# A hybrid decoder block: an order of work changed in the front, the last expert cut into pieces, and the final normalisation spread over three engines

### What does this kernel compute?

```python
def hybrid_layer(x, ...):                       # x: (1, 256, 2048)
    h = rmsnorm(x, g_norm_mix)
    q, k, v, u = split(h @ w_in)                # 16 query heads, 2 key/value heads, u: 1024 channels
    attn = sliding_window_attention(q, k, v, attn_sinks, rel_bias_table)
    ssm = s5_mixer(u, ..., w_glu, b_glu)        # scan over time, GELU, y * sigmoid(y @ w_glu + b_glu)
    mixed = concat([rmsnorm(attn, g_attn_out), rmsnorm(ssm, g_ssm_out)])
    x = x + mixed @ w_out
    return x + hierarchical_moe(rmsnorm(x, g_norm_ffn), ...)

def hierarchical_moe(h, ...):                   # 4 groups x 8 experts, top 1 group, top 2 experts in it
    ...
    for g in range(4):
        gate = einsum('td,edf->tef', t, w_gate[g])      # 2048 -> 512 for each of the 32 experts
        up = einsum('td,edf->tef', t, w_up[g])
        hid = silu(gate) * up * wgt
        out = out + einsum('tef,efd->td', hid, w_down[g])
    return out

out = rmsnorm(x, g_final)
```

### Which lines change?

Five things are done.

1. **Start of the front.** TensorE computes the first half of piece 1 before the product that spreads the row norms. The keys are computed before `ssm_output(0)`. VectorE takes `u_piece(2)` before `scan(0)`.
2. **Attention and gated linear unit.** TensorE transposes head pair b before it computes the scores of pair b+2. The sigmoid and product steps of the gated unit move one turn later (turns 6 to 9 of the loop, not 5 to 8), and `attn_rows` stands between the sigmoids and what follows them.
3. **Routing.** Fewer filler matmuls (`keep_busy`, 4 and 2, not 6 and 3). Only the first of four row-scale products is made before expert 0's hidden rows; the other three come after its transposes. VectorE computes the indices of the extra blocks before it takes the row scales.
4. **The last expert.** Its gate and up weights come in four pieces of four chunks each, gate and up of a quarter side by side in one slot. Its down weights come in two halves of the output columns.
5. **The end.** The last adds go by column half first, over six PSUM banks. GpSimd multiplies the first 1024 columns by `g_final`, ScalarE scales them by the reciprocal root, and VectorE does both for the other 1024. ScalarE loads the table of the root ahead of the squares.

```diff
@@ sync
+            for q in range(4):
+                sp.wait_ge(consumed, NPRE + RING * (LAST - 1) + q + 1)
+                for m, name in enumerate(("w_gate", "w_up")):
+                    dst = ring[ring_of(q)][:, 2048 * m:2048 * m + 2048].rearrange("p (c n) -> p c n", c=4)
+                    sp.dma_start(dst, a[name].rearrange("e (p c) f -> e p c f", p=P)[LAST, :, 4 * q:4 * q + 4, :]).then_inc(landed[ring_of(q)], 16)
+            for h in range(2):
+                sp.wait_ge(consumed, NPRE + RING * (LAST - 1) + DOWN_A + h + 1)
+                sp.dma_start(slot3(ring_of(DOWN_A + h), 4), a["w_down"].rearrange("e (p c) d -> e p c d", p=P)[LAST, :, :, 1024 * h:1024 * h + 1024]
+                             ).then_inc(landed[ring_of(DOWN_A + h)], 16)
@@ gpsimd
+            pool.wait_ge(gfin_in, 16)
+            for b in range(TB):
+                pool.wait_ge(summed, 8 * nx + (8 * NE + 2 * b + 2))
+                pool.tensor_tensor(result[:, b, 0:1024], x1[:, b, 0:1024], g_fin[:, 0:1024], ALU.mult).then_inc(gained, 1)
@@ scalar, glu_gates and the attention loop
                     nc_s.activation(sgate[c % 2], psum[:, 0, T * (c % 2):T * (c % 2) + T], ACT.Sigmoid, bias=b_glu[:, c:c + 1]).then_inc(glu_sig, 1)
+                attn_rows(rows)
                 for c in (2 * j, 2 * j + 1):
                     y_parts(c)
...
-                if b >= 2:
+                if 2 <= b < 6:
                     attn_rows(b - 2)
+                if b >= 6:
+                    glu_gates(b - 6, b - 2)
...
-                if 5 <= b < 9:
-                    glu_gates(b - 5)
@@ scalar, the end
+            nc_s.activation(stat[:, 26:27], half_pi[:, :], ACT.Sqrt).then_inc(fin_root, 1)
+            for i, (h, b, g) in enumerate(LAST_ROWS):
+                n = 2 * h + g
+                sc.wait_ge(summed, 8 * nx + (8 * NE + i + 1))
+                if i >= 2:
+                    sc.wait_ge(fin_sq, i - 1)
+                nc_s.activation(sel[:, i % 2, :], x1[:, b, 512 * n:512 * n + 512], ACT.Square, accum_out=tok_sq[:, b, n:n + 1]).then_inc(fin_sq, 1)
...
+            for b in range(TB):
+                sc.wait_ge(fin_rstd, b + 1)
+                sc.wait_ge(gained, b + 1)
+                nc_s.activation(result[:, b, 0:1024], result[:, b, 0:1024], ACT.Copy, scale=stat[:, 30 + b:31 + b]).then_inc(fin_first, 1)
@@ vector
+            u_piece(2)
             scan(0)
-            u_piece(2)
             u_piece(3)
...
-            v.wait_ge(scales_mm, 1)
-            nv.tensor_copy(row_scales[:, :, :], psum[:, 2, 0:2 * NE * XM].rearrange("p (m n) -> p m n", n=2 * NE)).then_inc(scales_out, 1)
...
+            v.wait_ge(scales_mm, 1)
+            nv.tensor_copy(row_scales[:, 0, :], psum[:, 2, 0:2 * NE]).then_inc(scales_out, 1)
...
+            for i, (h, b, g) in enumerate(LAST_ROWS):
+                v.wait_ge(comb_mm, 8 * nx + (8 * (NE - 1) + i + 1))
+                xs = x1[:, b, 1024 * h + 512 * g:1024 * h + 512 * g + 512]
+                TT(xs, psum[:, LAST_BANKS[i], :], xs, ALU.add).then_inc(summed, 1)
...
+                STT(result[:, b, 1024:D], x1[:, b, 1024:D], stat[:, 30 + b:31 + b], g_fin[:, 1024:D], ALU.mult, ALU.mult).then_inc(fin_ready, 1)
@@ tensor, the front
             project_first()
+            w = take().rearrange("p (c n) -> p c n", c=DC)
+            column_products(1, w, 0)
...
-            project(1)
+            column_products(1, w, 1)
...
-            ssm_output(0)
-            pe.wait_ge(u_out, 4)
+            pe.wait_ge(u_out, 3)
             w = take().rearrange("p (c n) -> p c n", c=DC)
             keys(w)
+            ssm_output(0)
             ssm_inject(1)
+            pe.wait_ge(u_out, 4)
             values(w)
...
             for b in range(8):
+                attn_transposes(b)
                 if b + 2 < 8:
                     attn_scores(b + 2)
-                attn_transposes(b)
...
-            keep_busy(6)
+            keep_busy(4)
...
-            keep_busy(3)
+            keep_busy(2)
@@ tensor, the last expert
+            def last_expert():
+                pe.wait_ge(hs_ready, LAST)
+                for q in range(4):
+                    w = weights(LAST, q, 16).rearrange("p (m c n) -> p m c n", m=2, c=4)
+                    for c in range(4):
+                        st, sp_ = q == c == 0, q == c == 3
+                        mm(psum[0:64, 0, :], hs[:, 4 * q + c, :], w[:, 0, c, :], start=st, stop=sp_)
+                        last = mm(psum[64:128, 0, :], hs[:, 4 * q + c, :], w[:, 1, c, :], start=st, stop=sp_)
+                    last.then_inc(consumed, 1)
+                    if q == 2:
+                        pe.wait_ge(summed, 8 * LAST)
+                        combine(LAST - 1, 0)
+                combine(LAST - 1, 1, range(3))
+                turn(LAST)
+                combine(LAST - 1, 1, range(3, 4))
+                pe.wait_ge(hid_ready, NE)
+                for h in range(2):
+                    w = weights(LAST, DOWN_A + h).rearrange("p (c n) -> p c n", c=4)
+                    for c in range(4):
+                        for g in range(2):
+                            last = mm(psum[64 * g:64 * g + 64, 2 + h, :], hid[:, c, :], w[:, c, 512 * g:512 * g + 512],
+                                      start=(c == 0), stop=(c == 3))
+                    last.then_inc(consumed, 1)
```

More of the change, by code:

```diff
@@ L249, in hymba_block @@
         y_hi_ready, y_lo_ready, comb_mm, summed = (sem(n) for n in ("y_hi_ready", "y_lo_ready", "comb_mm", "summed"))
-        fin_sq, fin_rt, fin_ready, stored = (sem(n) for n in ("fin_sq", "fin_rt", "fin_ready", "stored"))
+        fin_sq, fin_rt, fin_root, fin_rstd, gained, fin_first, fin_ready, stored = (sem(n) for n in (
+            "fin_sq", "fin_rt", "fin_root", "fin_rstd", "gained", "fin_first", "fin_ready", "stored"))
         counts = view(keep, [NE])
@@ L313, in hymba_block @@
         FIRST, FIRST_SIDE = 0, 1
+        LAST = NE - 1
+        LAST_ROWS = [(h, b, g) for h in range(2) for b in range(TB) for g in range(2)]
+        LAST_BANKS = (4, 5, 6, 7, 0, 1, 4, 5)
         ring_of = lambda k: (PRE + k) % RING
@@ L411, in _ @@
             sp.dma_start(g_fin[:, :], a["g_final"].partition_broadcast(P)).then_inc(gfin_in, 16)
-            with sp.Fori(1, NE - 2) as i:
+            with sp.Fori(1, NE - 3) as i:
                 for k in range(GATE_B, RING):
@@ L426, in _ @@
             for b in range(TB):
-                for h in range(2):
-                    sp.wait_ge(fin_ready, 2 * b + h + 1)
-                    cols = slice(1024 * h, 1024 * h + 1024)
+                for done, cols in ((fin_first, slice(0, 1024)), (fin_ready, slice(1024, D))):
+                    sp.wait_ge(done, b + 1)
                     sp.dma_start(out[P * b:P * (b + 1), cols], result[:, b, cols]).then_inc(stored, 16)
@@ L674, in y_parts, with glu_gates @@
                 nc_s.activation(mix_hi[:, 8 + c, :], gated_y[c % 2], ACT.Copy, scale=g_ssm[:, c:c + 1]).then_inc(y_hi_out, 1)
-            def glu_gates(j):
+            def glu_gates(j, rows):
                 sc.wait_ge(glu_mm, 2 * j + 2)
@@ L756, in _ @@
             scale_at = row_scales.rearrange("p m n -> p (m n)")
-            with sc.Fori(1, NE) as e:
+            with sc.Fori(1, LAST) as e:
                 silu(e, scale_at[0:64, bass.ds(e, 1)])
                 hidden_and_rows(e)
+            silu(LAST, scale_at[0:64, LAST:LAST + 1])
+            sc.wait_ge(hidT_mm, NE)
+            nc_s.copy(hid[:, :, :], psum[:, 1, :].rearrange("p (m t) -> p m t", m=4)[:, :, P - CAP:P]).then_inc(hid_ready, 1)
+            for h in range(2):
+                sc.wait_ge(consumed, RING * LAST + (NPRE + DOWN_A + h + 1))
+                nc_s.copy(y_hi[:, h, :], psum[:, 2 + h, :]).then_inc(y_hi_ready, 1)
             sc.wait_ge(routed, 1)
@@ L1043, in _ @@
                     normalise(b - 1)
+                if b in (1, 3, 5):
+                    q_piece(6 + b // 2)
                 if b == 1:
                     skip(1)
[L1046 to L1048 removed]
+                if b >= 6:
+                    glu_gated(b - 6)
                 if b >= 2:
@@ L1204, in gate, with add_rows @@
                 STT(gated_h[64:128, :], psum[64:128, 0, :], col, gated_h[64:128, :], ALU.mult, ALU.mult).then_inc(gated, 1)
[L1206 to L1211, removed]
+            def add_rows(block_no, b):
+                for n in range(4):
+                    v.wait_ge(comb_mm, 8 * block_no + (4 * b + n + 1))
+                    xs = x1[:, b, 512 * n:512 * n + 512]
+                    TT(xs, psum[:, 4 + n, :], xs, ALU.add).then_inc(summed, 1)
             def places_and_rows(block_no, row):
@@ L1221, in _ @@
             v.nop().then_inc(summed, 8)
+            v.wait_ge(scales_out, 1)
             gate(0, row_scales[64:128, 0, NE:NE + 1])
+            v.wait_ge(scales_mm, 2)
+            nv.tensor_copy(row_scales[:, 1:XM, :], psum[:, 2, 2 * NE:2 * NE * XM].rearrange("p (m n) -> p m n", n=2 * NE)).then_inc(routed, 1)
+            v.wait_ge(routed, 1)
```

(77 more changed lines are left out.)

14 lines of the change are left out of this document (3 added, 11 removed).

### Where does the old version spend its time?

How to read it: one execution, slowest core, us unless ns; L and a number is a source line. 1 busy time by engine, 2 the same in 40 slices (tenths; PEclk the granted TensorE clock), 3 DMA queues, 4 the chain that set the end, 5 groups by cost and what they waited for, 6 DMA issues and landing times.

```text
span 1372.6 us, 15482 instructions
## 1 busy us (share of the span) xinstructions
PE 1234.4 (90%) x5850; PEld 652.5 (48%) x5850; DVE 481.3 (35%) x831; ACT 269.0 (20%) x487; POOL 69.7 (5%) x77
## 2 busy tenths in 40 slices
PE   6999988689998999989988998889898989899886
PEld 6889967578875333333333333333333333333332
DVE  6892623345653222322222322222332222332225
ACT  4664353443423000000000000000000000000002
POOL 3320000000000000000000000000000000000000
PEclk9988999899999999999999999999999999999997
DMA  8230922147366899999999999999999999999992
GB/s 283 96 107 4 181 82 103 62 162 264 141 291 276 364 429 428 429 428 428 428 429 428 429 429 428 429 428 429 429 428 428 429 428 429 429 428 429 428 429 109
DMA packets 62969, 454.26 MB, mean 331 GB/s; under 512 B 5563, under 2 KB 26332, under 8 KB 37724
## 3 DMA queue, kind: packets, MB, share of 16 engines
q1 hardware_dynamic: 61788, 452.88, 80.7%
q10 hardware_dynamic: 1152, 0.98, 0.2%
HBM read 451.35 MB, written 2.49 MB: 331 GB/s over the span
## 4 chain that ended last, share of the span: by engine, by line
PE 45%; DMA 43%; DVE 8%; issue 2%; ACT 1%; SPq 1%; DVEq 0%; ACTq 0%
DMA ring_mem<-in_w_up 42%; PE psum L1592 18%; PE psum L1285 4%; PE psum L1437 3%; PE psum L1480 2%; PE psum L1615 2%; PE psum L1482 2%; PE psum L1481 2%; PE psum L1593 1%; PE psum L1555 1%; SPq L388 1%; PE psum L1353 1%; PE psum L1351 1%; ACT ring_mem L610 1%; PE psum L1352 1%
## 5 line engine op out<-in xcount | busy, mean ns | idle before, releaser
L1592 PE MATMUL psum<-ring_mem,arena 128*64 128x512 f32 x1008 | 462.2, 613 | 62.0 <-DMA ring_mem<-in_w_up 62.0
L1593 PE MATMUL psum<-ring_mem,arena 128*64 128x512 f32 x1008 | 463.3, 615 | 0.0
L1592 PEld LDWEIGHTS psum<-ring_mem,arena 128*64 128x64 f32 x1008 | 138.8, 141 | 357.4 <-issue 357.3
L1615 PE MATMUL psum<-ring_mem,arena 128*64 128x512 f32 x1024 | 238.8, 621 | 0.5 <-issue 0.5
L1204 DVE SCALAR_TENSOR_TENSOR arena<-psum,arena 64x512 f32<-64x512 f32 x32 | 24.2, 757 | 484.8 <-ACT arena L743 484.6
L1211 DVE TENSOR_TENSOR arena<-psum,arena 128x512 f32<-128x512 f32 x256 | 156.0, 682 | 1.9 <-PE psum L1628 0.9
L1615 PEld LDWEIGHTS psum<-ring_mem,arena 128*64 128x64 f32 x1024 | 73.7, 143 | 150.3 <-issue 150.3
L1593 PEld LDWEIGHTS psum<-ring_mem,arena 128*64 128x64 f32 x1008 | 138.8, 141 | 0.0
L743 ACT ACTIVATE arena<-psum,arena 64x512 f32<-64x512 f32 x32 | 21.9, 684 | 484.8 <-PE psum L1593 484.8
L1219 DVE TENSOR_TENSOR y_lo<-psum,y_hi 128x512 fp32r<-128x512 f32 x64 | 41.2, 686 | 186.1 <-ACT y_hi L750 186.1
L1285 PE MATMUL psum<-arena,ring_mem 128*128 128x256 f32 x448 | 103.2, 391 | 0.0
(11 more groups left out here) (323 smaller groups left out, 1053.3 us busy)
## 6 DMA issues: line engine op xcount, KB each, us to landing
ring_mem<-in_w_down SPq DMA_DIRECT2D x64, 2048.0 KB, 18.2
ring_mem<-in_w_gate SPq DMA_DIRECT2D x63, 2048.0 KB, 16.1
ring_mem<-in_w_up SPq DMA_DIRECT2D x63, 2048.0 KB, 20.5
ring_mem<-in_w_in SPq DMA_DIRECT2D x8, 2048.0 KB, 9.3
ring_mem<-in_w_out SPq DMA_DIRECT2D x8, 2048.0 KB, 8.5
arena<-in_x SPq DMA_DIRECT2D x4, 1024.0 KB, 6.0
ring_mem<-in_w_glu SPq DMA_DIRECT2D x2, 2048.0 KB, 7.6
ring_mem<-in_w_in SPq DMA_DIRECT2D x2, 1024.0 KB, 12.5
```

The source lines that it names most:

```text
L1592: g = mm(psum[0:64, 0, :], rows[:, 8 * half + c, :], wg[:, c, :], start=st, stop=sp_)
L1593: u = mm(psum[64:128, 0, :], rows[:, 8 * half + c, :], wu[:, c, :], start=st, stop=sp_)
L1615: last = mm(psum[64 * (n % 2):64 * (n % 2) + 64, 2 + n // 2, :], hid[:, 2 * half + c, :], w[:, c, 512 * n:512 * n + 512], start=(half == 0 ...
```

### What were the times without the change?

| what | us |
|---|---|
| median of 3 runs (lowest, highest) | 1363.61 (1362.33, 1374.37) |
| profiled execution's own time | 1374.26 |
| its span in the trace | 1372.6 |
| TensorE matmul busy | 1234.4 (90%) |
| VectorE busy | 481.3 (35%) |
| ScalarE busy | 269.0 (20%) |
| GpSimd busy | 69.7 (5%) |
| DMA read | 451.35 MB, mean 331 GB/s over the span |

### Did it help?

The edit saved 3.8% of the run time.

The changed kernel took 1317.6 us in the median (four runs, 1314.82 to 1319.54), the kernel before 1368.99 us beside it (four runs, 1362.33 to 1374.43). The ratio of the runs is 0.9615, with a 95% interval from 0.9567 to 0.9662 (the two medians give 0.9625), so the change made the kernel nearly 4% faster. In all sessions the kernel before fell either between 1361.8 and 1366.5 us or between 1374.4 and 1377.0 us, so its median moves between 1363.6 and 1374.6 us from session to session; here two of the four runs lie in each group, and the gain is some 45 us from the one and 57 us from the other. The changed kernel's runs stay within 5 us. The two traced executions have spans of 1372.6 and 1316.1 us, 56.5 us apart; the one of before is a long one.

A forecast was written before the change was run, and what follows sets the result against it. The expert loop was taken as bound by its weight stream at 429 GB/s. Tail 9 to 10 us plus front 12 gave 21 to 22, less one or two, subtracted from the 1363.6 us median: 1343 us, range 1334 to 1353.

The forecast's parts named there:

- the loop's term: Attention loop: of TensorE's 17.6 us wait for VectorE's normalised probabilities, moving the gated unit's step a turn later gives back 8 us.
- The start: Start of the front: the first half of piece 1 fills most of the 3.7 us wait for the norms; 3 us counted.
- The end: Tail of about 30 us after the weight stream stops: three gains there sum to 9 to 10 us.
- Gate and up in quarters: Last expert: about half of the last 8.7 us of gate and up is done before the last weights land, 4 to 5 us.
- Down weights cut by columns: Last expert: the first half's rows are copied while the second is computed, about 2 us off.
- the final product shared: Kernel's end: three engines share the final product and the two token blocks' chains are joined, about 3 us off 14.
- Routing and fillers: Front: shorter filler matmuls give about 1 us; routing work moved behind the first hidden rows counts nothing.
- the 1 to 2 that the prediction took off: Front to weight stream: one or two us subtracted from 21 to 22 because not every front gain reaches the stream.
- That gains in the front move the whole stream: Weight stream of the experts: gain in what comes before it starts, 12 us summed, moves the whole stream forward.
- The strongest way to the other side: Attention loop stays bound by its chain over three engines, TensorE waits elsewhere in the start; only the tail counts, 1354 us.
- the worst case: Loop stays bound, GpSimd's product comes last, median falls among long executions: 1378 us; slower by over 1% had chance 0.04.

### Why was the prediction wrong?

The forecast was 1343 us with a range of 1334 to 1353; the time was 1317.6. The direction was right and the size was not: 51.4 us were gained where 20 to 22 were forecast.

**The main cause** of the gain is the order of work in the attention loop, above all in VectorE's queue. In it, steps that wait for TensorE's most recent product (the gated unit's product and the query pieces) stood ahead of the maxima and probabilities that TensorE's next transposes need, so that in five of eight turns first VectorE waited for TensorE and then TensorE for VectorE. With only the loop put back as it was, the changed kernel took 1350.4 us, 32.8 us more, out of the 51.4 us gained. With only the gated unit's steps put back, on ScalarE and VectorE, it took 18.6 us more, and 11.2 us more with only the query pieces and TensorE's order of scores and transposes. The parts within these two edits were not tried alone.

**The step that failed** is the loop's term: "I take 8 us back" of a wait of 17.6 us, put down to the gated unit's step. It was wrong in four ways.
- Less than half of the wait was counted, with no row for the half that was to stay. None of it stayed: the transposes no longer wait for VectorE, and what is left is one wait of 1.8 us for ScalarE.
- The wait was not all the gated unit's. Put back alone, it brought back three waits of the transposes, 14.7 us; the query pieces and the order of scores and transposes brought back two, 3.7 us.
- Two other waits of the same loop, 4.5 us for a query piece and 2.5 us for the rest of the values, were left out, though they stood in the same list of TensorE's waits. Together 24.6 us of waits stood there.
- The granted clock was left out. In the loop's second half it was 0.82, and TensorE was busy for 42.6 us with work that takes 34.4 at 1.00. With the gated unit's steps alone put back, that half took 21.1 us longer in the trace, 14.7 in waits and 6.4 in slower instructions. Fillers in those waits restored a product from 8.53 to 7.07 us in the one turn in which no more than 1.23 us of wait was left. The Trainium skill, page "TensorE: Matmul & The Clock Gate", section "What's actually happening", says that the array runs at 1.2 GHz when it has been idle and at 2.4 GHz when busy. The trace agrees with these two levels: in the long execution of the kernel before, the granted clock stood at 0.50 from 98 to 116 us and at 1.00 from 116 to 120, and in the loop transposes took 1.54 us behind a wait and 0.88 us without one.

**The start** was forecast at 3 us for a wait of 3.7, that for the row norms. With the start put back alone, the kernel took 8.7 us more in the median. Its waits are 3.6 and 1.4 us, and the shortest run with it was 5.9 us above the changed kernel. The long execution of before also ran the first state-space output at a clock of 0.57: 18.5 us for what takes 10.6 later in the same trace. I did not read that row. This stretch at the lower clock likely also parts the longer from the shorter runs of the kernel before, though no shorter one was traced, and I subtracted from a median (1363.6 us from three runs) that another session would have put higher.

**The end** was forecast at 9 to 10 us. With the end put back alone, the kernel took 6.2 us more. The sum missed, and its terms did too.
- Gate and up in quarters: 4 to 5 us forecast. The mechanism held, but against the kernel with only the end put back they finished 3.5 us sooner. The DMA moved 416 GB/s in the last 30 us of the stream, and 430 with the weights in halves.
- Down weights cut by columns, 2 us forecast, and the final product shared, 3 us forecast: both were to come off the 14 us behind the down products, so 5 us together. It was 3.3: 1.0 us up to the end of the last adds and 2.4 from there to the last product.
- Not forecast at all: 1.9 us between the hidden rows and the down products, where fewer rows of the expert before are combined.
- Left out as a cost: all stores now start together at the very end, and from the last product to the end of the span it takes 5.5 us, not 3.2.

**Routing and fillers.** From the loop's end to the gather 0.8 us were gained; 1 was forecast for the shorter fillers. From the gather to the end of the stream 3.3 us were lost, more than the 1 to 2 that the prediction took off; about 1 us of it is the slower stream at its end. In that stretch TensorE waited 2.0 us for expert 0's hidden rows (3.4 before) and then made the three postponed row-scale products in 5.03 us, 24 matmuls, where 32 had taken 3.73 before; and the down products of experts 0 to 3 took 8.9 to 8.4 us, where two of them took 7.0 in the trace before. These are readings of the traces; the routing was not put back alone.

**That gains in the front move the whole stream** held: 52.5 us ahead at the gather, 49.2 at the stream's end.

The strongest way to the other side, a loop bound by its chain over three engines, did not come: with the order changed, TensorE was busy for 90.0 of 92.4 us in the loop. The 1378 us that the prediction named for the worst case had no sum behind it.

### What carries over to other kernels?

When two engines that take their queues in order feed each other in a loop, list what each engine's queue holds between the arrival of an input and the result that the other one waits for, and put every step that needs the other engine's newest product behind it. An idle stretch of VectorE in front of one instruction (27.3 us in four waits for the sigmoid stood in the kernel before's list) is harmless only if nothing behind it was ready and wanted. When you price such a wait, take all waits of the loop, and add the slower instructions behind each one, read from the same instruction at both clocks.

The row of that list, from the kernel before (VectorE's waits, 161 to 290 us):

```profile
DVE arena L1029 <- ACT arena L681: 27.3, 4, 8.6
```

### What did the runs show of the hardware that was not expected?

- A wait of 1.4 us was followed by full clock in one execution and by a clock of 0.57 in another, over the same work. What made the difference was not found. The cost of such a wait is not a fixed number: the runs with that start spread over 8.9 us, those of the changed kernel over 4.7.
- Fillers of 3.70 us in a wait of 6 us did not keep the clock up (scores 1.66 us instead of 0.93); a filler of 1.98 us in a wait of about 3 us did.
- Four stores of 512 KB that start within 1.8 us landed 2.6 to 4.8 us after issue (3.7 in the median); spread over 4.4 us, each landed after 2.6 to 2.7.
- Gate and up weights in pieces of 1 MB, side by side in a slot, and down weights cut by columns moved at 416 GB/s in the last 30 us of the stream, whole pieces of 2 MB at 430. Which of the two cuts slows it was not tried.
- GpSimd multiplied two tiles of 128x1024 in 4.68 us, 2.34 us each, where VectorE took 1.29 us for a tile of the same size with two multiplications. The Trainium skill, page "GPSIMD Engine Reference", section "Elementwise — side-by-side cycle accounting", states 4497 ns for GpSimd against 2293 ns for VectorE for an add of 2048 elements in each partition. The measurement is close to it for GpSimd: two products of 1024 took 4.68 us.
